# Squares, mask columns and gate chain one to three chunks earlier; prefetch slots shared until chunk 142; attention rows laid out by head

### What does this kernel compute?

```python
proj = rmsnorm(x, g1) @ w_in              # q, k, v, r, a_lr, cb, cc, ch, cu, cv
loga = log_sigmoid(a_lr @ w_a2 + b_a) / 16
o, S = gla_chunked(q * DK ** -0.5, k, v, loga, S0)     # exact recurrence, 64-token chunks
o_gla = rmsnorm(o) * gla_g * silu(r)
o_conv = cb * conv3(cc * ch)
o_cm = gelu(cu) * (tril(W) @ layernorm(gelu(cv)) + bias)
h = x + concat(o_gla, o_conv, o_cm) @ w_out
y = rmsnorm(h + (silu(rmsnorm(h) @ w_gate) * (rmsnorm(h) @ w_up)) @ w_down)
```

### Which lines change?

- The squares of the token rows, for their mean square: one half of each of the four tiles goes from behind chunk 10 to behind chunk 9, the other from 12 to 11. The own rows' square goes from 12 to 9, in two halves into the `squares` buffer; their load is issued ahead of the last part of the token rows.
- GpSimd's mask columns (`cols_at`) go from the gates' buffer to the place of `squares`; the gates wait for no masks any more, the masks wait for the last square, and the copy of q waits for the masks.
- Gates, log-sigmoid, decays and the scaling of keys are hung one to three chunks earlier on PE, ACT and DVE.
- Slots: the two places of 8 slots each are used again and again until chunk 142, and the pairs in `SHARED` are left out after it; the first `hid_h` tile waits for that. `ax_h` and `ax_l` become one tile `ax` by head, so that 4 of the late slots come free at v1 and one 6 chunks later, rather than all at r0. Two more slots come one chunk earlier.

```diff
 RAW, RING = 5, 4
-SPARE, ONCE = 5, 3
+ROOM = 8
 MORE, LAST = 2, 2
-ONCE2, SPARE2 = 3, 5
-LATE = RAW + SPARE + ONCE + MORE + LAST
+LATE = RAW + ROOM + MORE + LAST
+SLOTS = LATE + ROOM
 XT = 4
...
-SINGLE_USE = [*range(RAW + SPARE, RAW + SPARE + ONCE), *range(LATE, LATE + ONCE2)]
-PAIRS = ((0, 1), (2, 3), (RAW, RAW + 1), (RAW + 2, RAW + 3), (RAW + SPARE + ONCE, RAW + SPARE + ONCE + 1),
-         (RAW + SPARE + ONCE + MORE, RAW + SPARE + ONCE + MORE + 1),
-         (LATE + ONCE2, LATE + ONCE2 + 1), (LATE + ONCE2 + 2, LATE + ONCE2 + 3))
+ROOM_SLOT = [RAW + (i - 3) % ROOM for i in range(ROOM)]
+SHARED = [*ROOM_SLOT[:4], *range(LATE, LATE + 4)]
+SHARED_LAST = FIRST["gate0"] + 23
+PAIRS = ((0, 1), (2, 3), *[(ROOM_SLOT[i], ROOM_SLOT[i + 1]) for i in range(0, ROOM, 2)],
+         *[(i, i + 1) for i in range(RAW + ROOM, SLOTS, 2)])
 PAIRED = FIRST["gate0"]
...
-    comes = [("ms", f"ax{2 * j + 1}", AX_FIRST + 2 * j + 1) for j in range(SPARE + ONCE)]
-    comes += [("ms", f"e{HEADS - 1}", FIRST["cc"]), ("ms", f"e{HEADS - 1}", FIRST["cc"])]
+    comes = [("ms", f"ax{2 * j + 1}", AX_FIRST + 2 * j + 1) for j in range(ROOM)]
+    comes += [("ms", f"e{HEADS - 1}", FIRST["cc"] - 1), ("ms", f"e{HEADS - 1}", FIRST["cc"] - 1)]
     comes += [("used", last_chunk("cv") + 1, last_chunk("cv") + 1 + j) for j in range(LAST)]
-    comes += [("used", last_chunk("v1") + 1, last_chunk("v1") + 1 + j // 4) for j in range(ONCE2 + SPARE2)]
+    late = 4 * [FIRST["v1"]] + [FIRST["v1"] + 6] + 3 * [FIRST["r0"]]
+    comes += [("used", c, c) for c in late]
     free = [(i, None) for i in range(RAW)]
...
                 ready = {slot: (i, after) for i, (slot, after) in enumerate(free)}
-                pair = min((p for p in PAIRS if p[0] in ready and p[1] in ready), key=lambda p: max(ready[q][0] for q in p))
+                pairs = [p for p in PAIRS if p[0] in ready and p[1] in ready and (r - XCH < SHARED_LAST or p[0] not in SHARED)]
+                pair = min(pairs, key=lambda p: max(ready[q][0] for q in p))
                 afters = [ready[q][1] for q in pair]
...
         slots.append((slot, uses[slot], [after]))
-        if slot not in SINGLE_USE:
-            free.append((slot, ("lo", r + 1)))
+        free.append((slot, ("lo", r + 1)))
         for j, (kind, what, chunk) in enumerate(comes):
...
-        once = over(0, "raw_once", [P, ONCE, CK * W], F32)
-        spare = over(ONCE * CK * W, "raw_spare", [P, SPARE, CK * W], F32)
+        room = over(0, "raw_room", [P, ROOM, CK * W], F32)
         x_tok = sb("x_rows", [P, KT, NT, P])
-        late = over(0, "raw_late", [P, ONCE2 + SPARE2, CK * W], F32)
+        late = over(0, "raw_late", [P, ROOM, CK * W], F32)
         hid_l = over(0, "hid_l", [P, FT, TW])
...
         loga_h = over((NT + 1) * 512, "loga_h", [P, NT, 512])
-        ax_h = over(0, "ax_h", [P, KT, HEADS, TW])
-        ax_l = over(KT * HEADS * TW, "ax_l", [P, KT, HEADS, TW])
+        ax = over(0, "ax", [P, HEADS, 2, KT, TW])
         x_lo_room = sb("x_lo", [P, 2 * KT * HEADS * TW], F32R)
...
         squares = over(0, "squares", [P, KT // 2, P], F32)
+        cols_at = over(0, "cols_at", [P, 2, TP], F32)
         q_tok = sb("q_tok", [TO, 512])
...
         ccb = sb("ccb", [TO, 512])
-        cols_at = E[:, E_LOGA:E_LOGA + 2 * TP].rearrange("p (n t) -> p n t", n=2)
         tab = over(0, "tab", [P, C + 2 * NCORES + 2 * NT + C], F32)
...
                 k0, k1 = X_PARTS[i]
+                if i == NT - 1:
+                    g.dma_start(xo[:], t["x_own"]).then_inc(load["xo"], 16)
                 g.dma_start(x_tok[:, k0:k1], t["x_tiles"][:, k0:k1]).then_inc(load[f"xtok{i}"], 16)
-            g.dma_start(xo[:], t["x_own"]).then_inc(load["xo"], 16)
             g.dma_start(wa2, t["w_a2"]).then_inc(load["wa2"], 16)
...
             g.wait_ge(s["own_hi"], 2)
+            g.wait_ge(s["ss_tok"], 2 * NT + 2)
             iota = tab[:, 0:C].unsqueeze(1).to_broadcast([P, NCORES, C])
...
             g.wait_ge(s["masks_made"], 2 * NT + 3)
-            g.wait_ge(s["std_own"], 1)
             g.memset(atk[:, :, 0:256], 0.0).then_inc(s["at_zero"], 1)
...
                 FIRST["cv"] + 1: [lambda: low_rank_gate(0), lambda: low_rank_gate(1)],
-                FIRST["cv"] + 6: [lambda: low_rank_gate(2), lambda: low_rank_gate(3)],
-                FIRST["cv"] + 7: [lambda: low_rank_gate(4)],
-                FIRST["q"] + 5: [short_decays],
+                FIRST["cv"] + 4: [lambda: low_rank_gate(2), lambda: low_rank_gate(3)],
+                FIRST["cv"] + 6: [lambda: low_rank_gate(4)],
+                FIRST["q"] + 4: [short_decays],
                 FIRST["cc"] + 5: [lambda: transposes("kwT", lambda i: kwT[:, i * P:(i + 1) * P], C, NT, "kw_t", 1, C)],
...
             for h in range(HEADS):
-                before.setdefault(FIRST["q"] + 6 + h, []).append(lambda h=h: decays(h))
+                before.setdefault(FIRST["q"] + 5 + h, []).append(lambda h=h: decays(h))
             for k in range(KT):
...
                 act.wait_ge(load["xo"], 16)
-                act.wait_ge(s["alr_mm"], 1)
-                act.wait_ge(s["own_hi"], 2)
-                chain(run(x_own_sq, xo[:], ACT.Square, accum_out=SS_OWN))
+                for half in range(2):
+                    act.wait_ge(s["ss_tok"], NT + half)
+                    run(squares[0:TO].rearrange("p k t -> p (k t)"), xo[:, half * (D // 2):(half + 1) * (D // 2)],
+                        ACT.Square, accum_out=SS_OWN2[:, half:half + 1]).then_inc(s["ss_tok"], 1)
+            def own_std():
+                act.wait_ge(s["sum_tok"], 2)
                 run(SS_OWN, SS_OWN, ACT.Sqrt, bias=EPS, scale=1.0 / D).then_inc(s["std_own"], 1)
-            x_own_sq = E[0:TO, E_KT:E_KT + D]
...
-                for part in ((0, 3), (1, 2))[half]:
+                for part in ((0, 1, 2), (3,))[half]:
                     act.wait_ge(load[f"xtok{part}"], 16)
                 if half or i:
-                    act.wait_ge(s["ss_tok"], NT * half + i)
-                k0 = half * KT // 2
+                    act.wait_ge(s["ss_tok"], (NT + 2) * half + i)
+                k0 = (1 - half) * KT // 2
                 run(squares[:], x_tok[:, k0:k0 + KT // 2, i, :], ACT.Square, accum_out=SS_HALF[:, i, half:half + 1])\
...
             def token_std(n, cols):
-                act.wait_ge(s["sum_tok"], 1)
+                act.wait_ge(s["sum_tok"], 2)
                 run(RS_TOK[:, cols], SS_TOK[:, cols], ACT.Sqrt, bias=EPS, scale=1.0 / D).then_inc(s["std_tok"], 1)
...
                     act.wait_ge(s["kw_done"], NT)
-                    nc.scalar.copy(ax_h[:, :, :, C:TW], f32(own_h[:, :, C:TW]).unsqueeze(2)
-                                   .to_broadcast([P, KT, HEADS, DS])).then_inc(s["xs_hi"], 1)
+                    nc.scalar.copy(ax[:, :, 0, :, C:TW], f32(own_h[:, :, C:TW]).unsqueeze(1)
+                                   .to_broadcast([P, HEADS, KT, DS])).then_inc(s["xs_hi"], 1)
                 bank, _, _ = ms(f"ax{n}")
...
                 g1 = vec[:, V_G1 + k:V_G1 + k + 1]
-                run(ax_h[:, k, :, 0:C], bank[:, 0:256].rearrange("p (h t) -> p h t", h=HEADS), ACT.Copy, scale=g1)
+                run(ax[:, :, 0, k, 0:C], bank[:, 0:256].rearrange("p (h t) -> p h t", h=HEADS), ACT.Copy, scale=g1)
                 run(sx_h[:, k, :], bank[:, 256:320], ACT.Copy, scale=g1).then_inc(s["ax_hi"], 1)
...
                     act.wait_ge(s["z_done"], 1)
+                if name == "q":
+                    act.wait_ge(s["masks_made"], 2 * NT + 2)
                 bank, free, _ = acc(name)
...
             def tiles_hi(name, dst, k0, done):
+                if name == "hidT0":
+                    act.wait_ge(s["lo_ready"], XCH + SHARED_LAST + 1)
                 act.wait_ge(s["tp_done"], tp_n(name))
...
             for i in range(NT):
-                at(10, token_squares, i, 0)
-                at(12, token_squares, i, 1)
-            at(12, own_squares)
-            at(13, token_std, 4, slice(0, 4))
-            at(FIRST["cv"] + 3, gates_out)
-            at(FIRST["cv"] + 7, log_sigmoid_exp, 0)
-            at(FIRST["q"], log_sigmoid_exp, 1)
+                at(9, token_squares, i, 0)
+                at(11, token_squares, i, 1)
+            at(9, own_squares)
+            at(11, own_std)
+            at(11, token_std, 4, slice(0, 4))
+            at(11, gates_out)
+            at(FIRST["cv"] + 5, log_sigmoid_exp, 0)
+            at(FIRST["cv"] + 7, log_sigmoid_exp, 1)
             at(FIRST["q"], log_sigmoid_exp, 2)
-            for n, c in enumerate((1, 2, 2)):
+            for n, c in enumerate((0, 1, 1)):
                 at(FIRST["q"] + c, log_sigmoid_ln, n)
-            at(FIRST["q"] + 3, loga_hi, 0)
-            at(FIRST["q"] + 4, loga_hi, 1)
-            at(FIRST["q"] + 8, final_decay)
+            at(FIRST["q"] + 2, loga_hi, 0)
+            at(FIRST["q"] + 3, loga_hi, 1)
+            at(FIRST["q"] + 7, final_decay)
             for h in range(HEADS):
-                at(FIRST["q"] + 9 + h, key_decay, h)
```

(56 more changed lines are left out.)

### What did one profiled run look like?

How to read it: one execution, slowest core, us unless ns; L and a number is a source line. 1 busy time by engine, 2 the same in 40 slices (tenths; PEclk the granted TensorE clock), 3 DMA queues, 4 the chain that set the end, 5 groups by cost and what they waited for, 6 DMA issues and landing times.

```text
span 720.5 us, 8974 instructions; the slowest of 8 cores (714.9 to 720.5 us)
## 1 busy us (share of the span) xinstructions
PE 673.0 (93%) x3290; PEld 428.7 (59%) x3290; DVE 551.9 (77%) x609; ACT 499.6 (69%) x613; POOL 32.0 (4%) x42
## 2 busy tenths in 40 slices
PE   3999989999999999999999999998998999999995
PEld 3997537688798455656655555554554555545553
DVE  4632577997798699989988877878777777878785
ACT  5535787877766888897767766656666665666674
POOL 0132700000000000000000000000000000000000
PEclk9999989999999999999999999999999999999998
DMA  8996358998796999999999999999999999999981
GB/s 245 318 323 181 114 159 268 289 290 278 241 281 188 305 341 318 326 339 341 343 326 342 342 342 343 334 333 339 342 343 337 337 336 337 345 335 337 340 301 39
DMA packets 39684, 214.69 MB, mean 298 GB/s; under 512 B 4899, under 2 KB 4916, under 8 KB 22218
## 3 DMA queue, kind: packets, MB, share of 16 engines
q1 hardware_dynamic: 37600, 206.11, 86.6%
q0 software_dynamic: 1888, 7.95, 3.7%
q10 hardware_dynamic: 152, 0.06, 0.0%
HBM read 212.93 MB, written 1.16 MB: 297 GB/s over the span
## 4 chain that ended last, share of the span: by engine, by line
DMA 43%; PE 29%; DVE 13%; ACT 7%; issue 5%; POOL 2%; SPq 0%; ACTq 0%; DVEq 0%; POOLq 0%
DMA raw_partner<-w_gu_in 24%; DMA raw_partner<-w_down_in 18%; DVE w_lo L1499 10%; PE bank L429 9%; PE bank L431 9%; PE bank L430 9%; ACT w_hi L1065 4%; POOL m_fac L399 1%; DMA raw<-w_in_in 1%; POOL u_fac L399 1%; ACT L707 1%; DVE early L1194 0%; ACT early L707 0%; PE bank L437 0%; PE bank L438 0%
## 5 line engine op out<-in xcount | busy, mean ns | idle before, releaser
L1499 DVE TENSOR_TENSOR w_lo<-raw,w_hi 128x1024 fp32r<-128x1024 f32 x125 | 149.8, 1222 | 61.9 <-ACT w_hi L1065 60.2
L1065 ACT CAST w_hi<-raw 128x1024 fp32r<-128x1024 f32 x125 | 127.4, 1047 | 55.8 <-DMA raw<-w_gu_in 17.7
L429 PE MATMUL bank<-w_hi,hn 128*68 128x512 f32 x352 | 141.2, 401 | 12.0 <-DVE w_lo L1499 10.7
L430 PE MATMUL bank<-w_hi,hn 128*68 128x512 f32 x352 | 138.3, 393 | 0.0
L431 PE MATMUL bank<-w_lo,hn 128*68 128x512 f32 x352 | 138.3, 393 | 0.0
L1499 DVE TENSOR_TENSOR w_lo<-raw_spare,w_hi 128x1024 fp32r<-128x1024 f32 x85 | 101.4, 1222 | 24.7 <-ACT w_hi L1065 23.9
L1065 ACT CAST w_hi<-raw_spare 128x1024 fp32r<-128x1024 f32 x85 | 86.4, 1050 | 34.5 <-DMA raw_spare<-w_gu_in 13.6
L1499 DVE TENSOR_TENSOR w_lo<-raw_late,w_hi 128x1024 fp32r<-128x1024 f32 x77 | 91.7, 1222 | 19.0 <-ACT w_hi L1065 16.4
L1065 ACT CAST w_hi<-raw_late 128x1024 fp32r<-128x1024 f32 x77 | 78.9, 1049 | 31.8 <-DMA raw_late<-w_gu_in 13.7
L429 PEld LDWEIGHTS bank<-w_hi,hn 128*68 128x68 f32 x352 | 48.5, 138 | 64.1 <-DVE w_lo L1499 24.5
L429 PE MATMUL bank<-w_hi,hid_h 128*68 128x512 f32 x176 | 70.7, 402 | 8.2 <-DVE w_lo L1499 7.4
(11 more groups left out here) (240 smaller groups left out, 986.1 us busy)
## 6 DMA issues: line engine op xcount, KB each, us to landing
raw<-w_in_in SPq DMA_DIRECT2D x50, 512.0 KB, 6.5
raw_spare<-w_gu_in SPq DMA_DIRECT2D x22, 1024.0 KB, 21.4
raw<-w_gu_in SPq DMA_DIRECT2D x22, 1024.0 KB, 21.3
raw_late<-w_gu_in SPq DMA_DIRECT2D x22, 1024.0 KB, 21.0
raw_partner<-w_gu_in SPq DMA_DIRECT2D x11, 1024.0 KB, 21.3
early<-w_gu_in SPq DMA_DIRECT2D x11, 1024.0 KB, 21.3
raw_spare<-w_down_in SPq DMA_DIRECT2D x11, 1024.0 KB, 21.5
raw<-w_down_in SPq DMA_DIRECT2D x11, 1024.0 KB, 21.5
```

The costliest lines, as they stand in the source:

```text
L429: pe.matmul(out, op_h, mv_h, start=first, stop=False)
L430: pe.matmul(out, op_l, mv_h, start=False, stop=False)
L1065: nc.scalar.copy(w_hi[:, c % RING, :, :].rearrange("p k f -> p (k f)"), w[:, 0:CK * W])\
L1499: v.tensor_tensor(w_lo[:, c % RING, :, :].rearrange("p k f -> p (k f)"), w[:, 0:CK * W], f32(w_hi[:, c % RING, :, :].rearrange("p k f -> p ...
```

### What were the times without the change?

| | before |
|---|---|
| median of 3 runs (us) | 725.36 (724.7 to 769.5) |
| profiled execution, its own time (us) | 722.34 |
| its span on the slowest core (us) | 720.5 |
| spans of the 8 cores (us) | 714.9 to 720.5 |
| PE, DVE, ACT busy in the span (us) | 673.0, 551.9, 499.6 |
| DMA moved | 214.69 MB, mean 298 GB/s |
| mean granted clock of the cores | 0.987 to 0.998 |

### Did it help?

The kernel now needs 1.3% less time.

| | before | after |
|---|---|---|
| median (us) | 725.33 | 715.79 (715.0 to 716.33, 4 runs) |
| ratio, 95% interval | | 0.9865 [0.9852, 0.9878] |
| profiled execution, its own time (us) | 722.34 | 716.33 |
| its span on the slowest core (us) | 720.5 | 714.5 |
| PE, DVE, ACT busy in that span (us) | 673.0, 551.9, 499.6 | 666.9, 553.9, 500.5 |

The change makes the kernel 1.35% faster, 9.8 us by the ratio. The profiled execution of before was itself 3 us quicker than its median, so the spans of the two traces differ by only 6.0 us; the timed runs decide.

A forecast was written before the change was run, and what follows sets the result against it. The weight stream was taken to bound the kernel late, PE, ACT and DVE to set the pace in 60 to 100 us. 725.4 - 9 (gate chain, squares, masks) - 1 (slots, attention rows) = 715.4 us, range 708 to 723.

The forecast's parts named there:

- its two terms: Squares, own row, masks and gate chain moved earlier: 9 us; shared slots and attention rows freed by head: 1 us.
- later the stream is full anyway: Late in the kernel DMA is always busy (400 to 500 us), so shared slots and attention rows by head bring 1 us.
- a microsecond saved in 60 to 100 us starts the full stream, and ends the kernel, a microsecond earlier: In 60 to 100 us PE, ACT and DVE set the pace, DMA share 0.43 and 0.42; savings reach the end fully.
- PE can take back most of its 11 us: PE loses 8 us in 80 to 100 us and about 3 in 100 to 120; 9 us taken as regained.
- 7.2 us of squares and a 3.7 us wait: ACT's path: four squares with reads (5.1 us) and own row (2.1) move into the k block, wait goes; 10.9 us off.
- ACT's wait of 3.7 us: After the cast at 79.1 us ACT waits 3.69 us for a DVE step awaiting masks, which end at 83.9 us.
- The clock was named: In 100 to 120 us, with 82 matmuls, some short, and the clock at 0.83, PE loses about 3 us.

### Why the total was right and its two terms were not

Forecast were 715.4 us, and 715.8 were measured: 9 us for the squares, masks and gate chain and 1 us for the slots. The total held by luck, because two errors cancel. With the squares, masks and gate chain moved up and the old slots, called the schedule alone here, the kernel took 0.9941 [0.9919, 0.9963] of the time before, 4.3 us; with the new slots and the old schedule 0.9911 [0.9887, 0.9934], 6.5 us. The forecast had the two terms at 9 to 1.

**Main cause of the measured outcome.** The gain of 9.8 us has two main parts of about equal size. One is that six places for weight chunks which were used once are used again until chunk 142: some 4.6 us. The other is the earlier gate chain: 4.3 us. With all of the change but the re-use, the kernel kept only 0.9929 [0.9908, 0.995]; with all of it but the early release of the late slots, 0.9877 [0.9846, 0.9908]; the whole has 0.9865. Re-use is the difference between 0.9929 and 0.9865, or between 0.9941 and 0.9877, 4.6 us each time and clear of the intervals. The early release adds about 1 us, not separated from nothing.

Both parts act in the same way: they bring bytes in before 300 us. From then to 600 us the DMA share is 0.99 to 1.00 in all six kernels, so what has landed by then is a lead that the later stream keeps. The kernel before had 78.5 MB in by 300 us (median of the cores of one execution). At 338 GB/s the leads over it are these, beside the gain in the timed runs:

| kernel | MB in by 300 us | lead (us) | gain timed (us) |
|---|---|---|---|
| all but the re-use | 79.6 | 3.2 | 5.1 |
| the schedule alone | 79.9 | 4.0 | 4.3 |
| the slots alone | 80.7 | 6.4 | 6.5 |
| all but the early release | 81.1 | 7.7 | 8.9 |
| the whole change | 82.1 | 10.6 | 9.8 |

**The step "later the stream is full anyway" failed.** The forecast took the full stream for a fact of the stage, and the slots were given 1 us. But before the change the DMA share from 220 to 240 us was 0.75. A chunk is 0.524 MB, 1.55 us of stream at 338 GB/s, while the kernel took 1.93 us a chunk from chunk 64 to 88 (213.5 to 259.9 us is 46.4 us for 24). There the stream is the faster: it fills every slot it has and then stands still, and of what the load queue waited from 200 to 300 us all but 0.4 us was for DVE's remainder, which frees a slot. From chunk 120 to 160 a chunk took 1.40 us (305.7 to 361.7 us), and there the lead is spent. That the share is full afterwards says nothing against more slots, since only what landed before counts. The re-use puts 25 places in circulation instead of 19. One transfer time for each of the six would be an estimated 9.3 us; 4.6 us were measured, and why it is half was not tested. With single use kept, the share was 0.99 from 220 to 240 us and fell to 0.87 from 280 to 300 us: the places were lacking. The forecast rested on no row between 120 and 300 us; the one for 220 to 240 us would have told.

**The step that a microsecond saved in 60 to 100 us starts the full stream, and ends the kernel, a microsecond earlier held.** A lead of 4.5 us at chunk 32 (128.0 us against 132.4) was still 4.5 us at chunk 140, and the schedule alone brought 4.3 us in the timed runs.

**The step "PE can take back most of its 11 us" failed.** It took back 4.5. The forecast counted 7.2 us of squares and a 3.7 us wait as one sum on ACT's path. The first half happened: six squares ran inside the k block, from 48.8 to 56.4 us, with 0.4 us of waiting for data, and the first Abs, where the log-sigmoid begins, started at 75.3 us instead of 85.8. But of the time that the squares had filled, ACT now stands idle 3.30 us for PE before its cast at 74.38 us, and its waits for DVE's gates, 3.69 and 0.56 us before, became 2.06 and 2.23 us, 4.3 us as before. On the two slowest cores the lead shrinks from 10.5 us at the first Abs to 7.4 at the second and 4.8 at the third, whose gate hangs behind chunk 16 in both kernels. The chain of waits shows what binds now. In the changed kernel from 74 to 95 us (start, length):

```profile
75.42 0.96 ACT log_terms L710
76.40 0.24 ACT L710
76.65 1.05 issue
77.70 1.06 ACT log_terms L710
78.76 0.94 ACT w_hi L1076
79.73 1.23 DVE w_lo L1510
80.95 0.67 DVE early L1195
...
81.76 0.76 DVE early L1195
...
82.70 1.07 ACT log_terms L710
```

Those lines are the hand-over itself: gates on DVE, Abs, table, Exp on ACT, and between them the casts and remainders of weight chunks that stand in the same two queues in order. PE issues 62 matmuls from 80 to 100 us, some 14 us of work at the 0.225 us of a full stretch, where it had 54. About 6 us of that stretch are still lost. So the work removed gave back less than half of its length, 4.5 of 10.9 us, and then the hand-over was the limit. That is read from the trace; no run took the hand-over away.

**Masks and squares were two chains of one length.** The forecast put ACT's wait of 3.7 us down to a DVE step that waits for the masks. In the kernel before, the squares held DVE up almost as long, and it waited only 0.28 us for the masks:

```profile
84.00 1.65 DVE L1184 SCALAR_TENSOR_TENSOR early<-bank,small,ex 128x512 f32<-128x512 f32 x2 [0.28 <-POOL m_fac L399]
```

With the change and the mask wait put back, DVE waited 10.35 us for the masks, and chunk 32 came 9 us later than in the changed kernel; with the squares behind chunk 10 instead of 9, and so the masks later too, it came 9 or 10 us later. In neither kernel did chunk 32 come before the 132.4 us of the kernel before. Both ran at a lower PE clock in that stage, which may be part of it, and what each is worth at the end was read only roughly.

**The clock was named but carried little of it.** On core 7 of the kernel before the granted clock was 0.91 and 0.83 in the two stretches from 80 to 120 us. On core 2 of the same execution it was 1.00 in both:

```profile
80.00:100.00 20.00, 15.72 (x59) 7.68 (x56) 12.23 (x17) 15.98 (x19) 6.28 (x5) 1.00 0.40 130
100.00:120.00 20.00, 17.01 (x83) 11.18 (x83) 17.28 (x20) 14.31 (x21) 0.00 (x0) 1.00 0.85 263
```

Its product of the queries, which DVE writes behind chunk 31, came at 131.24 us, no earlier than the median of 130.3. Counted from each core's low-rank copies, core 2 took 62.5 us to that product and six of the other seven took 62.9 to 63.0 us, so the full clock was worth about 0.4 us there. The last, core 1, whose clock was 0.74 from 80 to 100 us, took 64.7 us.

A word on reading PE: in the kernel before it was 16.1 us busy from 80 to 100 us for some 12 us of work, while its weight loads were busy 7.8 of 20 us, against 58 of 100 from 300 to 400. The Trainium skill, "Perfetto Trace Analysis", section "Identifying the Most-Contended Engine", says that matmul busy time is no good measure of how near the engine is to its limit and that weight-load busy time is one; the trace agrees.

### What carries over to other kernels?

A stream that shows as full late in a kernel is not proof that more buffers are worthless: look at the stretch in which the consumer is slower than the stream. One transfer time for each further buffer is an upper bound there; half of it was measured here (4.6 us for six). A better gauge is how many bytes have landed when the stream becomes the limit. A buffer that came free earlier was worth little here without more in circulation to hold the lead. When work is taken out of a chain that two engines hand back and forth, price the gain by the next chain behind it, not by the sum of what is removed: 10.9 us were removed here and 4.3 came back.

### What did the runs show of the hardware?

- With all eight cores streaming, a core drew 336 to 340 GB/s from 300 to 600 us, in the kernel before and in the changed one. The Trainium skill, "HBM Reference", section "Specifications (TRN2)", gives about 358 GB/s for each core of a pair when both stream; the trace shows 0.94 to 0.95 of that, so the figure of the trace is the one to plan with.
- The granted clock, a mean over the levels of 1.2 and 2.4 GHz, fell on seven of the eight cores of the kernel before to 0.74 to 0.91 in 80 to 100 us, where PE issued 53 to 59 matmuls; core 2, with 59, stayed at 1.00. In the changed kernel, with 60 to 62, it was 0.91 to 1.00. The Trainium skill, "TensorE: Matmul & The Clock Gate", Part 1, calls the lower level the default that activity releases; the trace agrees.
- A table switch on ACT cost 1.3 us and no more: the activation ahead of it ended at 76.38 us, the table loaded from 76.40 for 1.28 us, and the next activation started at 77.70.
